# Gated linear attention on eight cores: later gate products, two weight loads behind the first transposes, four banks for the first gate groups

### What is the reference?

```python
# one block, two branches side by side; S = 2048, D = 1024 per sequence
h = rmsnorm(x, g_in);  proj = h @ w_in           # split into the pieces used below
o_mla = mla_attention(q, k, v_mla)               # first branch: causal softmax attention
y_mla = (o_mla * silu(z_mla)) @ w_proj_mla       # z_mla: 512 columns of proj
o_gla = gla_chunked(q_g, k_g, v_g, log_a)        # second branch: chunks, with a state carried along
  # attn  = einsum('bhid,bhjd->bhij', q_in, k_in) * causal
  # o     = attn @ v + q_in @ state
  # state = decay * state + k_st^T @ v
y_gla = (rmsnorm(o_gla, g_gla) * silu(z_gla)) @ w_proj_gla   # z_gla: 1024 columns of proj
x = x + (sigmoid(gate_mla) * y_mla + sigmoid(gate_gla) * y_gla) @ w_out
out = rmsnorm(x, g_final)
```

### What does the change do?

Three things change, all in the second branch's stage. The product of a `zm` group becomes a step of its own (`zmul`) in the list, at the end of the next unit, where it stood ahead of the unit's mask on VectorE. GpSimd waits for the first two `kst` transposes to land before it starts the loads of `zm` and `wpm`. The first four groups use banks 7, 1, 5 and 6; from the fifth on they use 7 and 1 in turn, as before. No operation is added or left out.

```diff
@@ order_gla
     groups = zg + zm
     out = groups[:4] + [("kst", 0)]
     done = 4
+    late = []
     for i in range(2 * NT + 6):
+
+        late = late[-1:]
         if done < len(groups):
             out.append(groups[done])
+            if groups[done][0] == "zm":
+                late.append(("zmul",) + groups[done][1:])
             done += 1
...
         if 0 <= i - 6 < 2 * NT:
             out.append(("st2b", i - 6))
-    return out + groups[done:]
+        if len(late) == 2 or (late and done == len(groups)):
+            out.append(late.pop(0))
+    out += late
+    for g in groups[done:]:
+        out += [g, ("zmul",) + g[1:]]
+    return out
@@ build_program
         if st[0] in ("zg", "zm"):
-            B.take(st, (7, 1)[n_z % 2])
+
+            B.take(st, (7, 1, 5, 6)[n_z] if n_z < 4 else (7, 1)[n_z % 2])
             n_z += 1
@@ pool_program
         engine.memset(r3(rmask, 4)[:, :, 0:1], 0.0).then_inc(g_gcon, 1)
+
+        for k in range(2):
+            e.wait_ge(d_kst[k], 16)
         load_slot("zm")
         load_slot("wpm")
@@ dve_program
         for st in GLA:
-            if st[0] == "zm":
+            if st[0] == "zmul":
                 _, m, c = st
-                evacuated(st)
+                evacuated(("zm", m, c))
                 sl = oT[:, m, c * 512:(c + 1) * 512]
                 TT(out=sl, in0=sl, in1=zu[n_zm % 3], op=ALU.mult).then_inc(v_zm, 1)
                 n_zm += 1
```

### Where does the old version spend its time?

One profiled execution on the slowest core, in us unless ns is written; L12 is line 12 of the kernel. 1 busy time (PEld: TensorE's weight loads), 2 busy tenths in 40 slices (PEclk: granted clock), 3 DMA queues, 4 the chain that ended last, 5 costly groups with the idle time before them and its releaser, 6 DMA issues.

```text
span 763.3 us, 12032 instructions; the slowest of 8 cores (758.6 to 763.3 us)
## 1 busy us (share of the span) xinstructions
PE 715.3 (94%) x3704; PEld 343.6 (45%) x3704; DVE 385.4 (50%) x624; ACT 440.8 (58%) x784; POOL 60.7 (8%) x153
## 2 busy tenths in 40 slices
PE   4889988989989999999998999899999999999996
PEld 2534444444444444433334555344444444444442
DVE  5767654664355132366655988523222333233676
ACT  6587578788888798666665777532222111111544
POOL 4212010000000000000001333210000000000000
PEclk9999999999999999999999999999999999999999
DMA  6977081000000000600053554789210200000686
GB/s 157 235 195 119 8 131 21 1 15 1 1 15 1 1 1 0 104 8 0 1 90 63 78 79 86 112 175 196 47 41 3 52 1 1 0 1 1 210 311 252
DMA packets 37759, 53.71 MB, mean 70 GB/s; under 512 B 27569, under 2 KB 28081, under 8 KB 35650
## 3 DMA queue, kind: packets, MB, share of 16 engines
q1 hardware_dynamic: 34386, 33.48, 16.5%
q0 software_dynamic: 3312, 19.47, 15.2%
HBM read 56.28 MB, written 8.39 MB: 85 GB/s over the span
## 4 chain that ended last, share of the span: by engine, by line
PE 74%; issue 7%; ACT 7%; DMA 6%; DVE 5%; POOL 1%; SPq 0%; DVEq 0%; ACTq 0%; POOLq 0%
PE psum L989 14%; PE psum L915 7%; PE psum L999 7%; PE psum L984 7%; PE psum L931 7%; PE psum L885 6%; PE psum L903 5%; PE psum L818 5%; DMA arena<-x 4%; PE psum L978 4%; PE psum L922 2%; DMA arena<-arena 2%; ACT arena L1101 2%; PE psum L781 2%; PE psum L796 1%
## 5 line engine op out<-in xcount | busy, mean ns | idle before, releaser
L1101 ACT ACTIVATE arena<-psum 128x1024 bf16<-128x1024 f32 (+1 forms) x160 | 146.1, 935 | 30.3 <-PE psum L885 16.1
L1195 ACT ACTIVATE arena<-psum 128x512 f32<-128x512 f32 x64 | 38.2, 597 | 155.3 <-PE psum L989 155.3
L989 PE MATMUL psum<-arena 128*128 128x512 bf16 x512 | 120.9, 379 | 0.0
L885 PE MATMUL psum<-arena 96*128 96x512 bf16 (+1 forms) x320 | 89.1, 347 | 2.4 <-ACT arena L1101 2.0
L931 PE MATMUL psum<-arena 128*128 128x512 bf16 x384 | 89.8, 383 | 1.3 <-ACT arena L1157 1.3
L903 PE MATMUL psum<-arena 128*128 128x512 bf16 (+1 forms) x320 | 84.7, 346 | 5.5 <-DVE arena L1383 5.5
L989 PEld LDWEIGHTS psum<-arena 128*128 128x128 bf16 x512 | 50.0, 98 | 60.7 <-issue 0.5
L818 PE MATMUL psum<-arena 128*128 128x512 bf16 x256 | 74.0, 378 | 0.5 <-ACT arena L1020 0.2
L984 PE MATMUL psum<-arena 128*128 128x512 bf16 x256 | 60.5, 379 | 0.0
L915 PE MATMUL psum<-arena 128*128 128x512 bf16 x256 | 58.2, 380 | 0.4 <-DVE arena L1320 0.4
L1488 DVE SCALAR_TENSOR_TENSOR arena<-arena,psum 128x512 bf16<-128x512 f32 x32 | 22.0, 688 | 70.8 <-ACT arena L1195 70.8
(11 more groups left out here) (149 smaller groups left out, 1003.4 us busy)
## 6 DMA issues: line engine op xcount, KB each, us to landing
arena<-x SPq DMA_DIRECT2D x32, 512.0 KB, 6.0
arena<-w_blocks POOLq DMA_DIRECT2D x16, 1024.0 KB, 10.9
out<-arena SPq DMA_DIRECT2D x15, 512.0 KB, 3.8
arena<-w_cq POOLq DMA_DIRECT2D x3, 256.0 KB, 11.9
arena<-arena SPq DMA_DIRECT2D x12, 64.0 KB, 2.3
arena<-w_uq POOLq DMA_DIRECT2D x1, 576.0 KB, 8.0
arena<-w_ckv POOLq DMA_DIRECT2D x1, 512.0 KB, 18.1
arena<-w_ukv POOLq DMA_DIRECT2D x1, 512.0 KB, 12.9
```

Of the source, the lines that this page charges most:

```text
L885: mm = engine.matmul(bank(b + m)[:, n0:512], lhsT=Kall[0:96, i, kt * 128:(kt + 1) * 128], rhs=Qall[0:96, i, c * 512 + n0:(c + 1) * 512], s ...
L989: mm = engine.matmul(bank(b), lhsT=wg[:, kc, cols], rhs=hT[:, kc, sl], start=(kc == 0), stop=(kc == 7))
L1101: engine.activation(out=PT[u % NPT][:, :, n0:512], in_=bank2(b)[:, :, n0:512], func=AF.Exp, scale=SCALE).then_inc(B.drained[b], 1)
L1195: engine.activation(out=yt[n % 2], in_=bank(b), func=AF.Tanh, scale=0.5).then_inc(B.drained[b], 1)
```

### How long did it take before?

| what | before |
|---|---|
| median of 3 executions (lowest to highest) | 765.4 us (765.14 to 767.53) |
| profiled execution: its time, its span | 764.86 us, 763.3 us |
| spans of the eight cores | 758.6 to 763.3 us |
| TensorE matmuls, busy | 715.3 us (94%) |
| ScalarE, VectorE, GpSimd busy | 440.8, 385.4, 60.7 us |
| second branch's stage on TensorE | 389.8 to 507.9 us |
| TensorE busy from 420 to 460 us (two stretches of 20 us) | 20.00 and 20.00 us |
| one group of eight L931 matmuls there | 1.89 us |
| granted clock from 400 to 420 us, and in the other stretches of the stage | 0.91, 1.00 |
| DMA transposes (31), median from issue to landing | 3.1 us |
| 1 MB weight loads (16), median from issue to landing | 10.9 us |

### Faster or slower?

Change in run time: +0.43%.

The changed kernel took 769.26 us (median of 9 executions) against 765.55 us for the kernel before (9 executions beside them): ratio 1.0043, 95% interval 1.0025 to 1.0061. The forecast was 758 us, faster. Medians count every execution, while ratios leave out the slowest ones (of the changed kernel three of 781 to 782 us, in each of which one core, or two, ended 7 to 14 us behind the others), so a ratio here can lie a little off the quotient of its medians.

A forecast was written before the change was run, and what follows sets the result against it. TensorE was taken to bound the stage, its idle time there setting the end. Gains of 1.25 + 2.7 + 0.9 + 4.4 = 9.3 us, less 2 us for the third transpose, gave 7.4 us: 758 us, range 755 to 761.5 us.

The forecast's parts named there:

- up to 2.7 us for the first key transpose: Stage's start: the state's first update waits 2.71 us for a late transpose; with the loads behind the transposes this goes.
- a slow group behind that: Stage's start: the group after the first transpose wait took 2.77 us against 1.89 us; some 0.9 us more goes.
- 4.4 us for the mask: Stage's end: TensorE waits 4.4 us in all for VectorE's mask; with the product a unit later, all of it goes.
- VectorE's wait of 1.11 us for Silu: Stage's end: VectorE waits 1.11 us for ScalarE's Silu before each product, with the mask queued behind it.
- this crossing: Stage's start: the moved loads run across the third tile's transpose, landing it 3 to 4 us late; 2 us taken off.
- Three Silu buffers still suffice: Stage's end: with the product a unit later, three Silu buffers were still held to be enough; no size given.
- The bank term: Stage's start: the third group waits 1.25 us for a bank ScalarE empties late; with banks 5 and 6 this goes.
- The way to the other side: Loads delay the third, fourth and fifth transposes some 4 us each, clock falling after each; near 769 us; chance 0.03 slower.

### Why was the prediction wrong?

**What it got right: the waits it named are real and the change removes them.** It said that TensorE bounds the stage and that idle time taken away there comes off the time: 1.25 us for a bank, up to 2.7 us for the first key transpose, a slow group behind that (0.9 us, on the slowest core alone), and 4.4 us for the mask, 9.3 us in all. With the change whole and all four weight loads of the stage cut to 1/16 of their bytes, the kernel took 757.31 us, ratio 0.9874, some 9.7 us less than before, and TensorE's stage 107.7 us on average against 115.9 us. (VectorE's wait of 1.11 us for Silu, which it put before each product, stood before three of the first four, once it was 2.44 us, and before the later ones it was shorter or absent; the 4.4 us do not rest on it.)

**Main cause of the loss: the weight loads cross DMA transposes that TensorE's work waits for, the two moved loads at the start and two more at the end.** With the bytes of all four cut, the changed kernel took 757.31 us; with all four whole, 769.26 us. The two moved loads cross the third key transpose. The prediction saw this crossing and gave it 2 us, half of a price of 3 to 4 us. It cost more than the start gained. The transpose took 12.9 us where the median takes 3.1 us, and TensorE waited for it 3.3 to 6.2 us on the eight cores, 5.0 us on average, where the waits it replaced were 1.25 and 1.8 us on average. During that wait the granted clock fell, and the next group took 3.00 to 3.62 us in place of 1.89 us. With the products at their old place, the kernel with the moved loads had a ratio of 1.0042; with these loads cut to 1/16 of their bytes it had 0.9923: the bytes cost 1.2%, some 9 us. With the products late and the other two loads cut, the same bytes cost 1.0% (0.9974 against 0.9874). With the loads back at the stage's start and the rest of the change kept, the kernel was at 766.11 us, ratio 0.999.

The step that failed first is this term: it was put at 2 us, half of the full price, though the loads were to be issued just ahead of the transpose. By the prediction's own figures (leaving at about 404 us, 10.4 us under way, wanted near 410 us) the full price was already 4.4 us; it measured 5.0 us and, behind it, 1.1 to 1.7 us for the slow group, which the term left out.

**What the prediction did not see: the 4.4 us at the end went and 3.4 us came back.** This is the second step that failed. The prediction counted the wait for the mask as wholly gained and did not ask what the rest of the queue would meet once the mask was early. Two more loads of 1 MB, for the merge gates, are issued in the last 30 us of the stage, and they delay the transposes of the norm. Norm transposes there were late before the change too (8.4 us on the slowest core, where the median took 3.1 us), but no wait of TensorE came of it. VectorE and ScalarE wait for those transposes in the order of their queues; the bank's Silu stands behind ScalarE's wait, and the moved product behind VectorE's. "Three Silu buffers still suffice" was wrong there: Silu waited for a late product to free one, 10.81 us on one core in the run with the moved loads cut to 1/16. With only these two loads cut to 1/16, TensorE's idle time at the stage's end fell from 3.4 to 0.3 us and the kernel took 764.98 us, ratio 0.9974, in spite of the third transpose: against the whole change that is 0.7%, some 5 us.

**The slowest core sets the time.** The prediction reckoned with one core. With only the moved loads cut to 1/16, seven cores had a stage of 111.4 to 112.4 us, but on one a norm transpose took 17.9 us, TensorE idled 8.46 us for a bank, the stage took 121.2 us, and the time was 769.03 us. So taking away the moved loads' delay alone did not pay: the other pair's took the gain. With the products early as well, no core did so and the time was 760.59 us. The later product puts the Silu buffers behind waits for DMA, and the worst core pays.

**The bank term has no worth of its own.** With the loads first and four banks, the bank wait was gone and the wait for the first transpose had grown to 3.2 us on average, the old two in one. So the 1.25 us come off only when that transpose is on time as well. The sum was free to add both, since the change takes away both: with the moved loads behind the first two transposes TensorE did not idle until the third.

**The way to the other side.** The prediction's rival named the delayed transposes and 769 us, with a chance of 0.03. It counted three transposes of 4 us; only the third was waited for, longer, and the rest was the end. That its 769 us came out is in part luck. The chance was too small: the loads were known to take 10.9 us and to be issued within a few microseconds of a transpose wanted some 6 us later.

Open: why a `turn` transpose is at times held so much longer on one core than on the others, and whether the cores that ended 7 to 14 us behind in the changed kernel's slowest executions were held in this way, for no trace of those was kept. The banks alone and a fourth Silu buffer were not tried.

### What carries over to other kernels?

When a load is moved out of the way of one transfer, list every transfer that is wanted while it runs at its new place, and give each the full delay that a crossing has shown in the trace, not a share of it; here a transpose issued beside 2 MB of loads took 10 to 13 us in place of 3. When a step is moved back in an in-order queue, look at what can stop that queue behind it: if that is a DMA, the buffers that the step frees must last for the longest landing on the worst core, not for the usual pace. Shrinking a suspected transfer's bytes, with its issue and waits kept, tells contention from order in one run.

### What did the hardware show?

- Weight loads issued by GpSimd delay transposes issued by SyncE although they are issued on different queues: the third key transpose took 12.9 us on the slowest core with both loads whole, and no key transpose on any core took more than 4.5 us with all loads cut to 1/16. The Trainium skill says in "DMA: Bandwidth & Descriptors", section "Queues, rings and completion order", that each DMA engine takes turns between the queues it has work for, packet by packet. The delay agrees with engines that are shared; no run here shows the taking of turns itself.
- TensorE's clock fell in its waits and came back within a few microseconds. Stretches of 2 us of the kernel after, slowest core (stretch, its length, busy us and instructions of TensorE's matmuls and weight loads, VectorE, ScalarE and GpSimd, then granted clock, DMA share, GB/s):

```profile
414.00:416.00 2.00, 0.00 (x0) 0.00 (x0) 0.00 (x0) 0.00 (x0) 0.00 (x0) 1.00 0.92 173
416.00:418.00 2.00, 0.00 (x0) 0.00 (x0) 0.00 (x0) 0.00 (x0) 0.00 (x0) 0.84 1.23 172
418.00:420.00 2.00, 1.84 (x6) 0.87 (x7) 1.01 (x3) 0.05 (x1) 0.00 (x0) 0.50 0.42 86
420.00:422.00 2.00, 2.00 (x13) 1.07 (x11) 0.63 (x2) 2.00 (x8) 0.38 (x2) 0.80 0.00 0
```

TensorE stood still from 412 us on; the clock was at half, 1.2 of 2.4 GHz, as work came back at 418 us. The group behind this wait took 1.1 us more than at full clock. On the cores with complete matmul records it was 1.1 to 1.7 us, and not in step with the wait: 1.7 us behind 3.28 us on core 4, 1.1 us behind 5.96 us here. In the kernel before, the group behind the first wait was slow behind 2.71 us on core 7, and not on the other seven cores, behind 1.25 to 2.45 us. The same rows show the load itself: 172 to 173 GB/s, with the DMA engines taken all the time, while the transpose was waited for.
